# S5 combine: the products go to TensorE one by one, with a negated sine table

## The chip, the cores and the metric

The kernel runs on all 8 cores of one Trainium2 chip, one prompt sequence and 16 sample sequences on each core, with the same weights on every core and no exchange between cores. The metric is the device time of the slowest core in microseconds.

## What is computed

Two layers: an S5 state-space mixer and a gated-convolution mixer, each between two half-step SwiGLU FFNs. The change lies in the S5 mixer, of which the reference computes, for every group of 16 channels and 64 complex states:

```python
bu_re = jnp.einsum('gpc,lgc->lgp', bb_re, ug)
bu_im = jnp.einsum('gpc,lgc->lgp', bb_im, ug)
...
_, _, hs_re, hs_im = lax.associative_scan(_ssm_combine, (a_re, a_im, bu_re, bu_im), axis=0)
y = (jnp.einsum('gcp,lgp->lgc', c_re, hs_re) - jnp.einsum('gcp,lgp->lgc', c_im, hs_im))
y = y.reshape(L, D_MODEL) + d_skip * u
g = jax.nn.gelu(y)
```

The state's step is a complex number of magnitude mag and angle u. The kernel turns the input by -t*u, so that the scan is a real one with factor mag, and turns the result back by +t*u before the projection with C: with g1, g2 the scan's real and imaginary part, h_re = g1*cos - g2*sin and h_im = g1*sin + g2*cos.

## The kernel before

Channels lie on partitions (8 channel tiles `ct`), tokens along the free axis: 2048 prompt tokens and 128 sample tokens, cut into five pieces of 512, 512, 512, 512 and 128 columns. The program is written as a flat list of operations, each with its engine and the keys it reads and writes; each engine runs its own in the order in which they were added, and semaphore waits follow from the keys.

The S5 stage (`stage_s5`) works on 32 pairs of groups (`q`, four to a channel tile), and each pair on the five pieces; buffers alternate with the piece (`st`), tables with the pair (`tp`). For a pair `gen_tables` makes the angles on VectorE (DVE, L722 to L728) and sine and cosine of them on ScalarE (ACT, L730 to L735), in f32 and bf16; `gen_pair_consts` makes two masked input matrices `bpad` and a mask on GpSimd (POOL, L743, L747). Each piece then goes through:

- P1a: two matmuls on TensorE (L792), copied by ACT from PSUM to `pr`, `pi` (L795, L796).
- P1b: on VectorE four multiplies with the tables (L804 to L807, to `q1`..`q4`), then an add and a subtract (L813, L814). For the sample piece these two write `f1`, `f3` (L810, L811), which lie over the buffers `m1`, `m3`.
- P2: two scans on VectorE (L839, L841; for the sample piece L830, L833, L835), the results copied by ACT to bf16 `g1`, `g2` (L843, L844), and four short operations that carry the state on (L864 to L870; sample L851 to L858).
- P3: `m1` = g1*cos (L879) and `m4` = g2*cos (L882) on VectorE, `m2` = g2*sin (L880) and `m3` = g1*sin (L881) on POOL, then on VectorE m1 -= m2 (L883) and m3 += m4 (L884). TensorE adds three products in a PSUM bank (L890, L892 with C, L894 with the skip term), and ACT copies the 32 rows to `rstd` (L898), from which GELU is made after each fourth pair.

The loop over the 160 pieces is software-pipelined: in step i the list gets tables, constants and P1a of piece i+1, then P3 of piece i-2, then P1b of piece i, then P2 of piece i-1. So ACT's queue holds, in a step, `pr`/`pi` of i+1, the copy L898 of i-2, and then `g1`, `g2` of i-1; and VectorE's holds P3, P1b and P2 in this order, in one step of each pair behind L722 to L728.

Of the kernel before, what the change touches and what calls it, by code (L numbers as in the profile page):

```python
# [1123 lines left out]
```

How the kernel before makes its waits and increments, by code:

```python
    def finalize(self):  # L77
# [61 lines left out]
                node.ch = {}  # L139
        cnt = {}
        for e in self.ENGS:
            cnt[e] = {s: i + 1 for i, s in enumerate(sorted(signaled[e]))}
        self.n_sig = {e: len(cnt[e]) for e in self.ENGS}
        dcount = [0] * nds
        for (eng, fn, r, w, dma), (waits, tok) in zip(self.ops, plan):
            E = self.eng[eng]
            for wt in waits:
                if wt[0] == "e":
                    E.wait_ge(sems[wt[1]], cnt[wt[1]][wt[2]])
                else:
                    E.wait_ge(dsems[wt[1]], wt[2])
            ins = fn()
            if dma:
                s = tok[1] % nds
                ins.then_inc(dsems[s], 16)
                dcount[s] += 1
            elif tok[2] in cnt[eng]:
                ins.then_inc(sems[eng], 1)
        sp = self.eng["sp"]
        for s in range(nds):
            if dcount[s]:
                sp.wait_ge(dsems[s], 16 * dcount[s])
```

## Time and profile before

| | us |
|---|---|
| median of 3 runs | 5397.07 (5155.97 to 5398.29) |
| the profiled execution | 5156.02 |
| its span on the slowest core | 5155.0 |
| the eight cores' spans | 5148.1 to 5155.0 |
| last and first L839 (prompt scans of the S5 stage) | 2302.1, 857.9 |

The profile is of one execution. Its page gives busy time by engine; a timeline row is one instruction with its start and duration in us, and in square brackets the idle time of its engine before it with what ended it. TensorE's granted clock is given as a share of 2.4 GHz.

### The profile page before, as it was taken

What the parts mean: (1) busy time and instruction counts of PE and PEld (TensorE: products, weight loads), DVE (VectorE), ACT (ScalarE), POOL (GpSimd) and SP (SyncE); (2) the same over time, 40 slices, a digit from 0 to 9 for tenths busy, and PEclk for the clock granted to TensorE, in tenths of its full rate; (3) what the DMA queues carried; (4) which work ended last, traced back from release to release, by engine and by line L of the source; (5) the groups of instructions that cost most, each with busy time, mean ns of one, the idle gap of its engine ahead of it and who ended that gap; (6) DMA issues with size and microseconds to landing.
All of it is one profiled execution on the core that took longest, in us unless ns stands there. A gap on an engine that the chain in (4) does not pass through costs nothing.

```text
span 5155.0 us, 61981 instructions; the slowest of 8 cores (5148.1 to 5155.0 us)
## 1 busy us (share of the span) xinstructions
PE 3618.6 (70%) x18360; PEld 1673.0 (32%) x18360; DVE 2817.7 (55%) x5477; ACT 1080.2 (21%) x1870; POOL 948.1 (18%) x734
## 2 busy tenths in 40 slices
PE   4999993222222222227799999799998776999994
PEld 2444441000000000003344444344444333444442
DVE  4434337887787787784543434534344375343435
ACT  2111113333333333331211011211112101101111
POOL 0111111333333333331011111011110110111110
PEclk9999996555555555558999999999999888999997
DMA  4222210000000000003122222122221121222221
GB/s 151 66 79 70 74 50 1 0 1 1 0 1 0 0 1 1 0 1 95 45 70 74 72 74 60 50 82 66 80 68 43 50 72 36 70 62 82 66 74 70
DMA packets 334918, 252.25 MB, mean 49 GB/s; under 512 B 7552, under 2 KB 315008, under 8 KB 332544
## 3 DMA queue, kind: packets, MB, share of 16 engines
q1 hardware_dynamic: 334592, 248.28, 16.4%
q8 instruction: 158, 2.59, 0.2%
q14 instruction: 168, 1.38, 0.1%
HBM read 238.65 MB, written 9.61 MB: 48 GB/s over the span
## 4 chain that ended last, share of the span: by engine, by line
PE 62%; DVE 19%; issue 10%; POOL 4%; ACT 3%; DMA 1%; SPq 0%; DVEq 0%; POOLq 0%; ACTq 0%
PE ps L417 41%; PE ps L457 18%; DVE sb_s_A L839 3%; DVE sb_xn L392 2%; POOL sb_s_m L880 1%; PE ps L566 1%; DVE sb_s_m L884 1%; POOL sb_s_m L881 1%; DVE sb_s_q L807 1%; DVE sb_s_m L883 1%; DVE sb_s_q L814 1%; DVE sb_tmp L546 1%; PE ps L372 1%; ACT sb_sq L368 1%; DVE sb_s_ang L726 1%
## 5 line engine op out<-in xcount | busy, mean ns | idle before, releaser
L417 PE MATMUL ps<-sb_xn,sb_wbf 128*128 128x512 bf16 (+1 forms) x11520 | 2136.0, 348 | 173.4 <-DVE sb_xn L392 96.3
L417 PEld LDWEIGHTS ps<-sb_xn,sb_wbf 128*128 128x128 bf16 x11520 | 1033.7, 98 | 1272.9 <-issue 194.3
L441 DVE TENSOR_TENSOR sb_hid<-ps,sb_tmp 128x512 bf16<-128x512 f32 (+1 forms) x640 | 390.7, 612 | 1437.0 <-PE ps L417 1417.1
L457 PE MATMUL ps<-sb_hid,sb_wbf 128*128 128x512 bf16 (+1 forms) x5120 | 946.4, 347 | 0.0
L327 POOL CAST sb_wbf<-sb_stg 128x2048 bf16<-128x2048 f32 x216 | 407.6, 1895 | 2908.2 <-PE ps L417 1846.7
L890 PE MATMUL ps<-sb_s_m,sb_cft_re 128*32 128x512 bf16 (+1 forms) x160 | 83.3, 521 | 1143.4 <-DVE sb_s_m L884 1128.1
L462 DVE SCALAR_TENSOR_TENSOR sb_x<-ps,sb_x 128x512 f32<-128x512 f32 (+1 forms) x1280 | 757.9, 610 | 193.3 <-PE ps L457 140.3
L439 ACT ACTIVATE sb_tmp<-ps 128x512 f32<-128x512 f32 (+1 forms) x640 | 341.2, 533 | 2367.7 <-PE ps L417 2365.7
L457 PEld LDWEIGHTS ps<-sb_hid,sb_wbf 128*128 128x128 bf16 x5120 | 459.3, 98 | 483.3
L890 PEld LDWEIGHTS ps<-sb_s_m,sb_cft_re 128*32 128x32 bf16 x160 | 16.1, 101 | 1262.3 <-issue 1262.3
L880 POOL TENSOR_TENSOR sb_s_m<-sb_s_g,sb_s_sin 128x512 bf16<-128x512 bf16 (+1 forms) x160 | 179.6, 1122 | 965.5 <-ACT sb_s_g L844 543.3
L883 DVE TENSOR_TENSOR sb_s_m<-sb_s_m,sb_s_m 128x512 bf16<-128x512 bf16 (+1 forms) x160 | 141.9, 887 | 101.3 <-POOL sb_s_m L880 100.0
L898 ACT ACTIVATE sb_rstd<-ps 32x512 f32<-32x512 f32 (+1 forms) x160 | 83.8, 524 | 459.0 <-PE ps L894 458.4
L368 ACT ACTIVATE sb_sq<-sb_x 128x2176 fp32r<-128x2176 f32 x56 | 109.7, 2010 | 298.3 <-DVE sb_fence L288 187.5
L881 POOL TENSOR_TENSOR sb_s_m<-sb_s_g,sb_s_sin 128x512 bf16<-128x512 bf16 (+1 forms) x160 | 167.2, 1045 | 0.0
L839 DVE TENSOR_TENSOR_SCAN sb_s_A<-sb_s5s_mag,sb_s5s_cre,sb_s_q 128x512 f32<-128x512 f32 x128 | 164.3, 1283 | 0.0
L841 DVE TENSOR_TENSOR_SCAN sb_s_A<-sb_s5s_mag,sb_s5s_cim,sb_s_q 128x512 f32<-128x512 f32 x128 | 160.9, 1257 | 0.0
L380 DVE RECIPROCAL sb_rstd<-sb_rstd 128x512 f32<-128x512 f32 (+1 forms) x35 | 96.6, 2826 | 96.4 <-ACT sb_rstd L377 96.4
L392 DVE SCALAR_TENSOR_TENSOR sb_xn<-sb_x,sb_gvec,sb_rstd 128x512 bf16<-128x512 f32 (+1 forms) x240 | 141.4, 668 | 0.0
L372 PE MATMUL ps<-sb_sq,sb_onesr 128*128 128x512 f32 x280 | 79.6, 428 | 75.5 <-DVE sb_s5s_t L617 43.1
L843 ACT ACTIVATE sb_s_g<-sb_s_A 128x512 bf16<-128x512 f32 (+1 forms) x160 | 90.5, 565 | 172.8 <-DVE sb_s_A L839 157.5
L792 PE MATMUL ps<-sb_xn,sb_bpad_re 128*128 128x512 bf16 (+1 forms) x160 | 86.9, 543 | 28.8 <-DVE sb_xn L392 28.8
(144 smaller groups left out, 2433.6 us busy)
## 6 DMA issues: line engine op xcount, KB each, us to landing
sb_stg<-w_gu SPq DMA_DIRECT2D x256, 512.0 KB, 5.4
sb_stg<-w_dn SPq DMA_DIRECT2D x64, 1024.0 KB, 5.1
sb_stg<-w_in SPq DMA_DIRECT2D x24, 512.0 KB, 5.2
sb_x<-xT SPq DMA_DIRECT2D x8, 1088.0 KB, 17.9
yT<-sb_x SPq DMA_DIRECT2D x8, 1088.0 KB, 13.0
sb_stg<-w_glu SPq DMA_DIRECT2D x16, 512.0 KB, 5.4
sb_stg<-w_out SPq DMA_DIRECT2D x4, 1024.0 KB, 5.1
sb_stg<-btc_re SPq DMA_DIRECT2D x1, 512.0 KB, 12.2
```

The source lines that it names most:

```text
L327: self.pg.add("pool", lambda: nc.gpsimd.tensor_copy(wbf[:, 0:nelem], stg[:, 0:nelem]), r=[("stg", ss)], w=[("wbf", s)])
L368: pg.add("act", (lambda ct=ct, sl=sl: nc.scalar.activation(sq[:, sl, :], x[:, ct, :], AF.Square)), r=[("x", ct)], w=[("ar", "sq", sl)])
L392: pg.add(eng, (lambda E=E, ct=ct, n0=n0, nsz=nsz: E.scalar_tensor_tensor(xn[:, ct, n0:n0 + nsz], x[:, ct, n0:n0 + nsz], gvec[:, gi, ct:ct ...
L417: ins = nc.tensor.matmul(ps[:, b, 0:nsz], wv[:, h, k, :], rhs_fn(k, n0, nsz), start=(k == 0), stop=(k == KT - 1))
L439: pg.add("act", (lambda bg=bg, tm=tm, nsz=nsz: nc.scalar.activation(tm[:, 0:nsz], ps[:, bg, 0:nsz], AF.Silu)), r=[("ps", bg)], w=[("tmp", t)])
L441: pg.add("dve", (lambda bu=bu, tm=tm, j4=j4, n0=n0, nsz=nsz: nc.vector.tensor_tensor(hid[:, j4, n0:n0 + nsz], ps[:, bu, 0:nsz], tm[:, 0:ns ...
L457: ins = nc.tensor.matmul(ps[:, b, 0:nsz], wv[:, kk % 2, m * 128:(m + 1) * 128], hid[:, kk, n0:n0 + nsz], start=(kk == 0), stop=(kk == 3))
L462: pg.add("dve", (lambda m=m, b=b, n0=n0, nsz=nsz: nc.vector.scalar_tensor_tensor(x[:, m, n0:n0 + nsz], ps[:, b, 0:nsz], 0.5, x[:, m, n0:n0 ...
L839: pg.add("dve", (lambda: V.tensor_tensor_scan(A2[:, 0:csz], mb, A1[:, 0:csz], T["cre"][:, qs], ALU.mult, ALU.add)), r=[pk(st, "q1"), ("s5s ...
L880: pg.add("pool", (lambda: G.tensor_tensor(m2, g2, sw, ALU.mult)), r=[pk(st, "g2"), ks], w=[pk(st, "m2")])
L881: pg.add("pool", (lambda: G.tensor_tensor(m3, g1, sw, ALU.mult)), r=[pk(st, "g1"), ks], w=[pk(st, "m3")])
L883: pg.add("dve", (lambda: V.tensor_tensor(m1, m1, m2, ALU.subtract)), r=[pk(st, "m1"), pk(st, "m2")], w=[pk(st, "m1")])
```

## The change

A third bf16 table for each pair, `nsin16` = -sin, is made by ACT; it lies in one of the FFN's weight buffers, which nothing uses in this stage, and the fence after the stage also covers these buffers. In P3 `m2` is made with it. `m4` is made by POOL instead of VectorE, the subtract and the add are gone, and TensorE accumulates five matmuls instead of three: `m1` and `m2` with the real part of C, `m3` and `m4` with the imaginary part, and the skip term.

```diff
--- before.py
+++ after.py
@@ -247,6 +247,8 @@
                  "cos16": nc.alloc_sbuf_tensor_at("sb_s5_cos16_%d" % st, [128, 512], BF16, offset=o + 4096),
                  "sin16": nc.alloc_sbuf_tensor_at("sb_s5_sin16_%d" % st, [128, 512], BF16, offset=o + 5120),
                  "ang": nc.alloc_sbuf_tensor_at("sb_s5_ang_%d" % st, [128, 512], F32, offset=o + 6144)}
+            d["nsin16"] = nc.alloc_sbuf_tensor_at("sb_s5_nsin16_%d" % st, [128, 512], BF16,
+                                                  offset=self._sb_offset(self.wbf[st]))
             self.s5tab.append(d)
         self.gvec = nc.alloc_sbuf_tensor("sb_gvec", [128, 7, KT], F32)
         self.dvec = nc.alloc_sbuf_tensor("sb_dvec", [128, KT], F32)
@@ -729,6 +731,8 @@
                    r=[ka], w=[ka])
             pg.add("act", (lambda: A.activation(tb["sin32"][:], ang[:], AF.Sin)), r=[ka], w=[tabkey(tp, "sin32")])
             pg.add("act", (lambda: A.activation(tb["sin16"][:], ang[:], AF.Sin)), r=[ka], w=[tabkey(tp, "sin16")])
+            pg.add("act", (lambda: A.activation(tb["nsin16"][:], ang[:], AF.Sin, scale=-1.0)), r=[ka],
+                   w=[("wbf", tp, "nsin")])
             pg.add("act", (lambda: A.activation(ang[:], ang[:], AF.Abs)), r=[ka], w=[ka])
             pg.add("act", (lambda: A.activation(tb["cos32"][:], ang[:], AF.Sin, bias=hp[:], scale=-1.0)),
                    r=[ka, ("halfpi",)], w=[tabkey(tp, "cos32")])
@@ -874,27 +878,26 @@
             ct, q, qi, st, tp, smp, c0, csz, n = (pcd[k] for k in ("ct", "q", "qi", "st", "tp", "smp", "c0", "csz", "n"))
             tb, S, v3, tabv = views(pcd)
             g1, g2, m1, m2, m3, m4 = (v3(S[k][:, 0:csz]) for k in ("g1", "g2", "m1", "m2", "m3", "m4"))
-            cw, sw = tabv(tb["cos16"]), tabv(tb["sin16"])
-            kc, ks = tabkey(tp, "cos16"), tabkey(tp, "sin16")
+            cw, sw, nsw = tabv(tb["cos16"]), tabv(tb["sin16"]), tabv(tb["nsin16"])
+            kc, ks, kn = tabkey(tp, "cos16"), tabkey(tp, "sin16"), ("wbf", tp, "nsin")
             pg.add("dve", (lambda: V.tensor_tensor(m1, g1, cw, ALU.mult)), r=[pk(st, "g1"), kc], w=[pk(st, "m1")])
-            pg.add("pool", (lambda: G.tensor_tensor(m2, g2, sw, ALU.mult)), r=[pk(st, "g2"), ks], w=[pk(st, "m2")])
+            pg.add("pool", (lambda: G.tensor_tensor(m2, g2, nsw, ALU.mult)), r=[pk(st, "g2"), kn], w=[pk(st, "m2")])
             pg.add("pool", (lambda: G.tensor_tensor(m3, g1, sw, ALU.mult)), r=[pk(st, "g1"), ks], w=[pk(st, "m3")])
-            pg.add("dve", (lambda: V.tensor_tensor(m4, g2, cw, ALU.mult)), r=[pk(st, "g2"), kc], w=[pk(st, "m4")])
-            pg.add("dve", (lambda: V.tensor_tensor(m1, m1, m2, ALU.subtract)), r=[pk(st, "m1"), pk(st, "m2")], w=[pk(st, "m1")])
-            pg.add("dve", (lambda: V.tensor_tensor(m3, m3, m4, ALU.add)), r=[pk(st, "m3"), pk(st, "m4")], w=[pk(st, "m3")])
+            pg.add("pool", (lambda: G.tensor_tensor(m4, g2, cw, ALU.mult)), r=[pk(st, "g2"), kc], w=[pk(st, "m4")])
             by = self.bank()
             r0 = 32 * qi
-            hrv, hiv = S["m1"], S["m3"]
 
             def emitc():
-                nc.tensor.matmul(ps[r0:r0 + 32, by, 0:csz], self.cft["re"][:, q, :], hrv[:, 0:csz],
-                                 start=True, stop=False, tile_position=(0, r0))
-                nc.tensor.matmul(ps[r0:r0 + 32, by, 0:csz], self.cft["im"][:, q, :], hiv[:, 0:csz],
-                                 start=False, stop=False, tile_position=(0, r0))
-                return nc.tensor.matmul(ps[r0:r0 + 32, by, 0:csz], self.dm[:, ct, r0:r0 + 32], xn[:, ct, c0:c0 + csz],
-                                        start=False, stop=True, tile_position=(0, r0))
-            pg.add("pe", emitc, r=[pk(st, "m1"), pk(st, "m3"), ("cft", "re"), ("cft", "im"), ("dm", ct), ("xn", ct, n)],
-                   w=[("ps", by)])
+                o = ps[r0:r0 + 32, by, 0:csz]
+                tp_ = (0, r0)
+                nc.tensor.matmul(o, self.cft["re"][:, q, :], S["m1"][:, 0:csz], start=True, stop=False, tile_position=tp_)
+                nc.tensor.matmul(o, self.cft["re"][:, q, :], S["m2"][:, 0:csz], start=False, stop=False, tile_position=tp_)
+                nc.tensor.matmul(o, self.cft["im"][:, q, :], S["m3"][:, 0:csz], start=False, stop=False, tile_position=tp_)
+                nc.tensor.matmul(o, self.cft["im"][:, q, :], S["m4"][:, 0:csz], start=False, stop=False, tile_position=tp_)
+                return nc.tensor.matmul(o, self.dm[:, ct, r0:r0 + 32], xn[:, ct, c0:c0 + csz],
+                                        start=False, stop=True, tile_position=tp_)
+            pg.add("pe", emitc, r=[pk(st, "m1"), pk(st, "m2"), pk(st, "m3"), pk(st, "m4"), ("cft", "re"), ("cft", "im"),
+                                   ("dm", ct), ("xn", ct, n)], w=[("ps", by)])
             pg.add("act", (lambda: A.activation(yv[r0:r0 + 32, c0:c0 + csz], ps[r0:r0 + 32, by, 0:csz], AF.Copy)),
                    r=[("ps", by)], w=[("rstd", n, qi)])
             if pcd["last_of_ct"]:
@@ -940,7 +943,7 @@
                 P1b(pieces[i])
             if 0 <= i - 1 < NPC:
                 P2(pieces[i - 1])
-        self.arena_fence(extra=[("stg", 0), ("stg", 1)])
+        self.arena_fence(extra=[("stg", 0), ("stg", 1), ("wbf", 0), ("wbf", 1)])
         self.cmul_inplace(self.si, "fre", "fim")
         self.dma(self.o_sre_s, self.si["re"][:].rearrange("p a b -> p (a b)"), r=[("si", "re")])
         self.dma(self.o_sim_s, self.si["im"][:].rearrange("p a b -> p (a b)"), r=[("si", "im")])
```

VectorE's queue around P3 of a prompt piece (names: `sb_s5_<buffer>_<st>`), from the last operation of P2 on, before:

```order
L870 SCALAR_TENSOR_TENSOR sb_s5s_cre<-sb_s5_A2_1_62,sb_s5_cos32_0_78,sb_cty1 128x1
L879 TENSOR_TENSOR sb_s5_m1_1_72<-sb_s5_g1_1_70,sb_s5_cos16_0_80 128x512
L882 TENSOR_TENSOR sb_s5_m4_1_75<-sb_s5_g2_1_71,sb_s5_cos16_0_80 128x512
L883 TENSOR_TENSOR sb_s5_m1_1_72<-sb_s5_m1_1_72,sb_s5_m2_1_73 128x512
L884 TENSOR_TENSOR sb_s5_m3_1_74<-sb_s5_m3_1_74,sb_s5_m4_1_75 128x512
L804 TENSOR_TENSOR sb_s5_q1_1_66<-sb_s5_pr_1_64,sb_s5_cos16_0_80 128x512
L805 TENSOR_TENSOR sb_s5_q2_1_67<-sb_s5_pi_1_65,sb_s5_sin16_0_81 128x512
L806 TENSOR_TENSOR sb_s5_q3_1_68<-sb_s5_pi_1_65,sb_s5_cos16_0_80 128x512
L807 TENSOR_TENSOR sb_s5_q4_1_69<-sb_s5_pr_1_64,sb_s5_sin16_0_81 128x512
```

And the same place in VectorE's queue after the change (P3's first line is now L883, P1b begins at L808, P2's scans are L843, L845):

```order
L874 SCALAR_TENSOR_TENSOR sb_s5s_cre<-sb_s5_A2_1_62,sb_s5_cos32_0_78,sb_cty1 128x1
L883 TENSOR_TENSOR sb_s5_m1_1_72<-sb_s5_g1_1_70,sb_s5_cos16_0_80 128x512
L808 TENSOR_TENSOR sb_s5_q1_1_66<-sb_s5_pr_1_64,sb_s5_cos16_0_80 128x512
L809 TENSOR_TENSOR sb_s5_q2_1_67<-sb_s5_pi_1_65,sb_s5_sin16_0_81 128x512
L810 TENSOR_TENSOR sb_s5_q3_1_68<-sb_s5_pi_1_65,sb_s5_cos16_0_80 128x512
L811 TENSOR_TENSOR sb_s5_q4_1_69<-sb_s5_pr_1_64,sb_s5_sin16_0_81 128x512
L817 TENSOR_TENSOR sb_s5_q1_1_66<-sb_s5_q1_1_66,sb_s5_q2_1_67 128x512
L818 TENSOR_TENSOR sb_s5_q3_1_68<-sb_s5_q3_1_68,sb_s5_q4_1_69 128x512
L843 SCALAR_TENSOR_TENSOR sb_s5_A2_0_46<-sb_s5s_mag,sb_s5s_cre,sb_s5_q1_0_50 128x512
```

P1b's six operations stand directly behind m1 now; three operations are gone from between them.

POOL's queue at the end of one P3 and before the next pair's constants, before:

```order
L880 TENSOR_TENSOR sb_s5_m2_1_73<-sb_s5_g2_1_71,sb_s5_sin16_0_81 128x512
L881 TENSOR_TENSOR sb_s5_m3_1_74<-sb_s5_g1_1_70,sb_s5_sin16_0_81 128x512
L743 TENSOR_SCALAR sb_bpad_re1<-sb_btc_re,sb_cst 128x128
L743 TENSOR_SCALAR sb_bpad_im1<-sb_btc_im,sb_cst 128x128
L747 TENSOR_SCALAR sb_magmask1<-sb_cst,sb_s5s_mag 128x128
```

And in POOL's queue after the change:

```order
L884 TENSOR_TENSOR sb_s5_m2_1_73<-sb_s5_g2_1_71,sb_s5_nsin16_0_83 128x512
L885 TENSOR_TENSOR sb_s5_m3_1_74<-sb_s5_g1_1_70,sb_s5_sin16_0_81 128x512
L886 TENSOR_TENSOR sb_s5_m4_1_75<-sb_s5_g2_1_71,sb_s5_cos16_0_80 128x512
L747 TENSOR_SCALAR sb_bpad_re1<-sb_btc_re,sb_cst 128x128
L747 TENSOR_SCALAR sb_bpad_im1<-sb_btc_im,sb_cst 128x128
L751 TENSOR_SCALAR sb_magmask1<-sb_cst,sb_s5s_mag 128x128
```

One multiply, m4, has been added behind m3, ahead of the constants.

## Rows read from the trace of the kernel before

**Rows 1.** The page's busy time, share of the span and instructions, by engine.

```profile
PE 3618.6 (70%) x18360; PEld 1673.0 (32%) x18360; DVE 2817.7 (55%) x5477; ACT 1080.2 (21%) x1870; POOL 948.1 (18%) x734
```

**Rows 2.** Windows: stretch, length, busy us (instructions) by engine, granted clock, DMA.

```profile
1313.16:1321.59 8.43, 1.76 (x5) 0.41 (x5) 7.26 (x18) 2.94 (x6) 2.44 (x2) 0.50 0.00 1
1321.59:1330.18 8.59, 2.40 (x5) 0.41 (x5) 7.42 (x17) 2.25 (x6) 5.58 (x5) 0.50 0.00 0
1330.18:1340.75 10.57, 2.40 (x5) 0.41 (x5) 8.94 (x22) 6.10 (x11) 2.44 (x2) 0.50 0.00 0
1340.75:1348.57 7.82, 2.41 (x5) 0.42 (x5) 6.32 (x20) 3.35 (x8) 3.10 (x4) 0.50 0.00 0
1348.57:1354.53 5.96, 1.44 (x5) 0.36 (x5) 5.71 (x17) 1.54 (x4) 0.04 (x1) 0.50 0.01 3
```

**Rows 3.** Lines kept apart by shape, 900 to 2350: busy, mean ns, idle before.

```profile
L883 DVE TENSOR_TENSOR sb_s_m<-sb_s_m,sb_s_m 128x512 bf16<-128x512 bf16 x124 | 130.5, 1053 | 96.2 <-POOL sb_s_m L880 96.1
L880 POOL TENSOR_TENSOR sb_s_m<-sb_s_g,sb_s_sin 128x128 bf16<-128x128 bf16 x31 | 12.7, 409 | 131.6 <-ACT sb_s_g L844 127.9 <-DVE sb_s_m L879 3.7
```

**Rows 4.** Timeline of the first window: start, us, engine, line, operation.

```profile
1312.77 0.63 ACT L844 ACTIVATE sb_s_g<-sb_s_A 128x512 bf16<-128x512 f32 x1 [0.55 <-DVE sb_cty L864]
...
1313.16 0.43 DVE L879 TENSOR_TENSOR sb_s_m<-sb_s_g,sb_s_cos 128x512 bf16<-128x512 bf16 x1
...
1313.60 1.33 POOL L880 TENSOR_TENSOR sb_s_m<-sb_s_g,sb_s_sin 128x512 bf16<-128x512 bf16 x1 [6.02 <-ACT sb_s_g L844]
...
1314.90 1.14 POOL L881 TENSOR_TENSOR sb_s_m<-sb_s_g,sb_s_sin 128x512 bf16<-128x512 bf16 x1
1315.04 1.28 DVE L883 TENSOR_TENSOR sb_s_m<-sb_s_m,sb_s_m 128x512 bf16<-128x512 bf16 x1 [1.11 <-POOL sb_s_m L880]
1316.25 0.41 DVE L884 TENSOR_TENSOR sb_s_m<-sb_s_m,sb_s_m 128x512 bf16<-128x512 bf16 x1
1316.58 0.41 DVE L804 TENSOR_TENSOR sb_s_q<-sb_s_pr,sb_s_cos 128x512 bf16<-128x512 bf16 x1
...
1316.91 0.58 PE L890 MATMUL ps<-sb_s_m,sb_cft_re 128*32 128x512 bf16 x1 [6.98 <-DVE sb_s_m L884]
...
1317.72 0.63 PE L894 MATMUL ps<-sb_xn,sb_dm 128*32 128x512 bf16 x1
...
1318.45 0.59 ACT L898 ACTIVATE sb_rstd<-ps 32x512 f32<-32x512 f32 x1 [3.94 <-PE ps L894]
1318.59 1.27 DVE L839 TENSOR_TENSOR_SCAN sb_s_A<-sb_s5s_mag,sb_s5s_cre,sb_s_q 128x512 f32<-128x512 f32 x1
...
1320.02 0.63 ACT L843 ACTIVATE sb_s_g<-sb_s_A 128x512 bf16<-128x512 f32 x1 [0.98 <-DVE sb_s_A L839]
...
1321.59 0.42 DVE L879 TENSOR_TENSOR sb_s_m<-sb_s_g,sb_s_cos 128x512 bf16<-128x512 bf16 x1
```

**Rows 5.** Timeline of the third window, which has the angle computation.

```profile
1330.77 1.39 DVE L724 TENSOR_SCALAR sb_s_ang<-sb_s_ang 128x512 f32<-128x512 f32 x1
1331.83 1.33 POOL L881 TENSOR_TENSOR sb_s_m<-sb_s_g,sb_s_sin 128x512 bf16<-128x512 bf16 x1
1332.26 1.45 DVE L726 SCALAR_TENSOR_TENSOR sb_s_ang<-sb_cst,sb_s5s_u,sb_s_ang 128x512 f32<-128x512 f32 x1
1333.82 0.43 DVE L728 TENSOR_SCALAR sb_s_ang<-sb_s_ang 128x512 f32<-128x512 f32 x1
...
1334.34 0.63 ACT L730 ACTIVATE sb_s_sin<-sb_s_ang 128x512 f32<-128x512 f32 x1 [3.88 <-DVE sb_s_ang L728]
...
1337.38 0.29 DVE L810 TENSOR_TENSOR sb_s_f<-sb_s_q,sb_s_q 128x128 f32<-128x128 bf16 x1 [1.25 <-PE ps L894]
...
1338.75 0.59 ACT L898 ACTIVATE sb_rstd<-ps 32x512 f32<-32x512 f32 x1
...
1339.37 0.63 ACT L843 ACTIVATE sb_s_g<-sb_s_A 128x512 bf16<-128x512 f32 x1
```

**Rows 6.** Timeline of ACT in the fourth window.

```profile
1347.09 0.31 ACT L843 ACTIVATE sb_s_g<-sb_s_A 128x128 bf16<-128x128 f32 x1 [0.48 <-DVE sb_s_A L833]
```

## The prediction, made before the changed kernel had run

> **What bounds the kernel now.** Read first the busy shares of the page: TensorE 70%, VectorE 55%, POOL 18% of the span [rows 1]. They mislead here, for the change lies in one stage with a limit of its own, so I read next the windows over one pair of the S5 stage, cut at five neighbouring P3 blocks [rows 2]. One pair (five pieces: four prompt pieces of 512 columns and one sample piece of 128) takes 8.43 + 8.59 + 10.57 + 7.82 + 5.96 = 41.37 us. I call these windows a to e. VectorE is busy for 35.7 us of them and TensorE for 10.4 us at a granted clock of 0.50 (its 1.2 GHz level). The stage has 32 pairs, so 32 x 41.37 = 1324 us hang on VectorE's order.
>
> The timeline of window a [rows 4] shows what VectorE does in P3. It makes m1 (L879, start 0) and m4, waits 1.11 us until POOL's first multiply (L880) has ended, and then its subtract L883 takes 1.28 us, though the add behind it, of the same shape, takes 0.41 us. L883 ends 0.28 us after POOL's second multiply L881 ends. By line and shape, the 124 instructions of L883 with 512 columns took a mean of 1053 ns, with 96.2 us of idle time before them [rows 3]. So I read: a VectorE operation with two SBUF inputs and a POOL multiply don't run side by side, whatever the engines' busy shares say. Window c repeats it with other instructions: the angle computations L724 and L726 take 1.39 and 1.45 us beside POOL's multiplies, L728 behind them 0.43 us [rows 5].
>
> The Trainium skill says it as a rule: in SBUF — State Buffer, Who interferes with whom, a VectorE instruction with two SBUF inputs contends with a GpSimd instruction that reads SBUF, one shared port pair, held for a whole instruction; and Perfetto Trace Analysis, Optimizing Scalar/DVE Operations, adds that offloading between these two might not help. The trace agrees, with 1.28 us against 0.41 us. Counting VectorE's instructions alone, against this rule, the sum would be a gain of some 130 us (the first rival below); by the rule it is about nothing.
>
> **The change, step by step.** (Lines are those of the kernel before.) Removed from VectorE in each piece: m4, the subtract and the add. Added: a third POOL multiply; two matmuls in P3 (five for three); one ACT table per pair (nsin16). No transfer moves; the fence at the end additionally waits for two buffers last read long before it, which costs nothing.
>
> *Window a, VectorE.* Start-to-start of two of its bf16 operations is 0.33 us (L884 to L804), with L879 0.35. After the change VectorE goes from m1 straight on to the six operations of P1b, while POOL runs m2, m3, m4. How two engines that both want the port take turns is seen in window c: L724 was waiting when L880 ended, ran first, and L881 then took 1.33 us where it takes 1.14 undisturbed; L726 was waiting in its turn. So one VectorE operation slips in between two POOL multiplies. POOL: m2 from 0.44 to 1.77 as now, m3 to 3.06, m4 to 4.35 (each 1.33, overlapping by 0.04). VectorE: m1 at 0, q1 at 0.35, q2, q3 and q4 each caught behind one POOL multiply, q4 ending 0.28 after m4 at 4.63, the next start 0.08 before that at 4.55; the two sums take 0.67; the scan L839 starts at 5.22. Now it starts at 1318.59 - 1313.16 = 5.43. VectorE gains 0.2 us of the 1.0 us of instructions taken from it, since the POOL multiply gives 1.29 back.
>
> *Window a, the other chain.* TensorE's P3 now waits for POOL's m4 instead of L884. It starts 0.25 after it (as L890 after L884's end) at 4.60. L890 to L894 start is 0.81 for two, so four steps are 1.65 us, and the last matmul takes 0.63: end 6.88 (now 5.19). ACT's copy of the result (L898) follows 0.10 later at 6.98, and ACT's in-order queue holds g1 and g2 (L843, L844) behind that copy. From copy to g1 is 0.62 (window c, L898 to L843), so g1 starts at 7.60 and not at 6.86, ends at 8.23, and the next L879 can start at 8.33. So a is 8.33, -0.1 us. g2 then ends at about 8.8 and POOL's next multiply starts 0.2 us behind it (L844 to L880: 0.20). The whole ring from m2 to the next m2 is 3.91 + 0.25 + 2.28 + 0.10 + 0.62 + 0.58 + 0.63 + 0.20 = 8.57 us, no shorter than the present window: this new chain sits right on top of VectorE's.
>
> *Window b* ends at L722, which needs no g: -0.2. The bpad constants on POOL come 1.3 us later, still ahead of the piece that uses them.
>
> *Window c* is where it costs. Times from L722's start, 1330.18. POOL's m4 can't run before L726 has ended at 3.53, and then takes 1.14, to about 4.6. L728 now waits for it and ends at 4.9 instead of 4.07. L879 starts at 4.8 and ends at 5.2, five matmuls go from 5.45 to 7.73, and L810 (f1, which overwrites m1) waits for them: 7.85, now 7.20, so +0.65. ACT starts its tables 0.82 later (L730) and has one more, 0.6: g1 (L843) moves from 9.19 to 10.6, and the L879 behind it to 11.34, against 10.57. I take +0.8.
>
> *Window d*: POOL ends at 4.35, TensorE at 6.9, the copy starts at 7.0, and the small g1, now at 1347.09 - 1340.75 = 6.34 [rows 6], starts at 7.6; the next L879 at 7.6 + 0.31 + 0.1 = 8.0, against 7.82: +0.2.
>
> *Window e*: the three operations taken from VectorE are 128 wide; a 128-wide POOL multiply is 0.41 us [rows 3], about as much as they. I take -0.1.
>
> Sum for a pair: -0.1 - 0.2 + 0.8 + 0.2 - 0.1 = +0.6 us. Times 32: +19 us. GELU after every fourth pair waits for the copies of the same chain and is left as it is. Against the profiled execution, 5156.0 us, this gives **5175 us**. The median of the runs shown, 5397.07, lies 4.7% above it, with one of the three at 5155.97; the forecast is for an execution like the profiled one.
>
> **Bounds.** The turns at the port are in the trace only with other instructions, and not for three POOL multiplies in a row, so both ends are taken. Below: no exclusion at all. Then POOL's three multiplies take 3.4 us and the ring is 8.57 - 0.5 = 8.05; a and b get 0.5 shorter, c and d stay, e gets 0.4 shorter: -1.6 us a pair with c's port waits gone too, -51 us, 5105. Above: each of POOL's three turns costs 0.2 us more than in window c and ACT's steps as much: +2.0 a pair on top of +0.6, +83 us, 5240.
>
> **The rivals.**
> *The work is simply taken away.* If POOL's multiply hides behind VectorE's other work, the three operations save 3 x 0.33 = 1.0 us in each of 128 prompt pieces: -128 us, 5028. For it speaks that POOL is idle most of the time. Against it speak L883's 1.28 us, and the ring of 8.57 us, which by itself allows no more than the lower bound above. 4%.
> *POOL loses its turns.* VectorE goes first more than once; the point from which this decides is m4 starting only after 5.22, when the scans (1.27 us each, also with two SBUF inputs) begin. m4 then ends some 2.5 us later, and TensorE, the copy and g1 with it: +2.5 us in a, b and d, 32 x 7.5 = +240 us, 5415. Against it: L881 came after one VectorE operation, not two. 6%.
> *TensorE's clock rises.* The stage now has seven matmuls a piece for five and runs at 0.50. At the upper level five matmuls take about 1.2 us and not 2.3: a and b -0.2 each, c about -0.3, d -0.2, e -0.2, -35 us, 5121. Against it: no window of rows 2 has more than 0.50, and TensorE stays idle for more than half. 10%.
> *The likeliest*, ring and port as worked out: 80%, its own range 5105 to 5240.
>
> **How the numbers follow.** The range 5105 to 5240 is the likeliest's own and holds the clock case too; 90% by the cases, of which I leave one in ten to turns dearer than my bounds, so 8 in 10. 2%, about what a measurement of this kernel can tell from no change, is 103 us: 5053 to 5259. Only the first two rivals leave this band, plus a little for sizes beyond the bounds: faster 0.05, same 0.88, slower 0.07.
>
> **What would show it.** Right: POOL with three multiplies of about 1.3 us back to back; q2, q3, q4 at 1.2 to 1.3 us in place of L883; no idle VectorE behind m1; the copy into rstd followed at once by g1; window a near 8.3 us and c near 11.4. Wrong: q operations at 0.42 us beside a running POOL multiply (the port doesn't exclude them), a scan much over 1.3 us or m4 behind it (POOL loses turns), granted clock above 0.50 in the stage.

## The result, and the profile after

The changed kernel takes 5182.8 us at the median of ten runs; measured beside the kernel before, it takes 1.0051 of its time (95% interval 1.0037 to 1.0064), so it is half a per cent slower, by 26 us. Some executions of either kernel ran with one die or both at a lower clock and took some per cent longer, the median of 5397.07 among them; all comparisons here leave these out, and the kernel before then stands at 5156 to 5157 us.

The page's busy time by engine, of the kernel after:

```profile
PE 3726.1 (72%) x18680; PEld 1716.0 (33%) x18680; DVE 2881.4 (56%) x4997; ACT 1086.4 (21%) x1902; POOL 1172.8 (23%) x894
```

POOL is busy for 1172.8 us against 948.1 [rows 1]. VectorE has 480 instructions fewer and is busy for 2881.4 us against 2817.7, 64 us more. Fewer instructions, more busy time: this is the result in one row.

The windows over one pair, a to e, have the columns of [rows 2] and are cut at the same places, the P3 blocks, with L883 in the place of L879 and L724 in that of L722:

```profile
1319.76:1328.27 8.51, 2.62 (x7) 0.70 (x7) 8.21 (x15) 2.66 (x6) 3.96 (x3) 0.50 0.01 2
1328.27:1336.53 8.26, 3.26 (x7) 0.78 (x7) 8.21 (x13) 2.05 (x6) 7.59 (x6) 0.50 0.00 0
1336.53:1347.88 11.35, 3.26 (x7) 0.70 (x7) 8.70 (x19) 6.80 (x12) 4.11 (x3) 0.50 0.00 0
1347.88:1355.88 8.00, 3.26 (x7) 0.70 (x7) 7.15 (x16) 2.36 (x6) 3.80 (x3) 0.50 0.00 0
1355.88:1361.65 5.77, 1.66 (x7) 0.58 (x7) 5.71 (x14) 2.49 (x6) 1.53 (x3) 0.50 0.00 0
```

The pair takes 41.89 us against 41.37. Windows c and d have grown (10.57 to 11.35, 7.82 to 8.00), a hardly (8.43 to 8.51), and b and e have become shorter (8.59 to 8.26, 5.96 to 5.77). The granted clock is 0.50 in all five windows of this pair, with seven matmuls in each instead of five. It is not so in the whole stage; that is taken up with the rivals below. The lines kept apart by shape, 900 to 2375 us, show who shares the SBUF port (columns as in rows 3):

```profile
L885 POOL TENSOR_TENSOR sb_s_m<-sb_s_g,sb_s_sin 128x512 bf16<-128x512 bf16 x124 | 171.2, 1380 | 0.0
L886 POOL TENSOR_TENSOR sb_s_m<-sb_s_g,sb_s_cos 128x512 bf16<-128x512 bf16 x124 | 165.3, 1333 | 0.0
L884 POOL TENSOR_TENSOR sb_s_m<-sb_s_g,sb_s_nsin 128x512 bf16<-128x512 bf16 x124 | 157.0, 1266 | 528.3 <-ACT sb_s_g L848 514.7 <-ACT sb_s_pr L799 13.5
...
L810 DVE TENSOR_TENSOR sb_s_q<-sb_s_pi,sb_s_cos 128x512 bf16<-128x512 bf16 x122 | 142.8, 1170 | 0.0
L809 DVE TENSOR_TENSOR sb_s_q<-sb_s_pi,sb_s_sin 128x512 bf16<-128x512 bf16 x122 | 139.5, 1143 | 0.0
L811 DVE TENSOR_TENSOR sb_s_q<-sb_s_pr,sb_s_sin 128x512 bf16<-128x512 bf16 x122 | 139.4, 1143 | 0.0
```

Of P1b's four multiplies the last three take 1.14 to 1.17 us each; before, P1b's first one took 0.41 [rows 4]. The subtract (L883 of the kernel before), which was the one operation of P3 and P1b that took so long, 1.05 us [rows 3], is gone. The timeline of window a:

```profile
1319.76 0.42 DVE L883 TENSOR_TENSOR sb_s_m<-sb_s_g,sb_s_cos 128x512 bf16<-128x512 bf16 x1
...
1320.10 0.42 DVE L808 TENSOR_TENSOR sb_s_q<-sb_s_pr,sb_s_cos 128x512 bf16<-128x512 bf16 x1
1320.14 1.38 POOL L884 TENSOR_TENSOR sb_s_m<-sb_s_g,sb_s_nsin 128x512 bf16<-128x512 bf16 x1 [4.25 <-ACT sb_s_g L848]
1320.43 1.38 DVE L809 TENSOR_TENSOR sb_s_q<-sb_s_pi,sb_s_sin 128x512 bf16<-128x512 bf16 x1
...
1321.49 1.33 POOL L885 TENSOR_TENSOR sb_s_m<-sb_s_g,sb_s_sin 128x512 bf16<-128x512 bf16 x1
1321.73 1.37 DVE L810 TENSOR_TENSOR sb_s_q<-sb_s_pi,sb_s_cos 128x512 bf16<-128x512 bf16 x1
1322.78 1.33 POOL L886 TENSOR_TENSOR sb_s_m<-sb_s_g,sb_s_cos 128x512 bf16<-128x512 bf16 x1
1323.02 1.37 DVE L811 TENSOR_TENSOR sb_s_q<-sb_s_pr,sb_s_sin 128x512 bf16<-128x512 bf16 x1
1324.31 0.41 DVE L817 TENSOR_TENSOR sb_s_q<-sb_s_q,sb_s_q 128x512 bf16<-128x512 bf16 x1
...
1324.46 0.58 PE L893 MATMUL ps<-sb_s_m,sb_cft_re 128*32 128x512 bf16 x1 [7.34 <-DVE sb_s_q L811]
...
1324.98 1.27 DVE L843 TENSOR_TENSOR_SCAN sb_s_A<-sb_s5s_mag,sb_s5s_cre,sb_s_q 128x512 f32<-128x512 f32 x1
...
1326.12 0.63 PE L897 MATMUL ps<-sb_xn,sb_dm 128*32 128x512 bf16 x1
...
1326.85 0.59 ACT L901 ACTIVATE sb_rstd<-ps 32x512 f32<-32x512 f32 x1 [5.80 <-PE ps L897]
...
1327.46 0.63 ACT L847 ACTIVATE sb_s_g<-sb_s_A 128x512 bf16<-128x512 f32 x1
...
1328.00 0.62 ACT L848 ACTIVATE sb_s_g<-sb_s_A 128x512 bf16<-128x512 f32 x1
1328.27 0.42 DVE L883 TENSOR_TENSOR sb_s_m<-sb_s_g,sb_s_cos 128x512 bf16<-128x512 bf16 x1 [0.24 <-ACT sb_s_g L847]
```

Two things are to be seen. First, L809, L810 and L811 each begin just after a POOL multiply has begun and end about 0.3 us after it has ended. Second, the order of L901, L847, L848 and L883: ACT copies the P3 result at 1326.85 and only then g1, at 1327.46, and L883 waits for g1 (0.24 us). The releaser beside L893 is VectorE's L811, since that ended last; in the code the five matmuls wait for m1 to m4 alone, and in window b the profile puts the same wait down to POOL's L886. The timeline of window c:

```profile
1339.21 1.18 DVE L730 TENSOR_SCALAR sb_s_ang<-sb_s_ang 128x512 f32<-128x512 f32 x1
1340.08 1.33 POOL L886 TENSOR_TENSOR sb_s_m<-sb_s_g,sb_s_cos 128x512 bf16<-128x512 bf16 x1
1340.32 1.37 DVE L883 TENSOR_TENSOR sb_s_m<-sb_s_g,sb_s_cos 128x512 bf16<-128x512 bf16 x1
...
1342.04 0.58 PE L893 MATMUL ps<-sb_s_m,sb_cft_re 128*32 128x512 bf16 x1 [5.92 <-DVE sb_s_q L809]
...
1344.51 0.29 DVE L814 TENSOR_TENSOR sb_s_f<-sb_s_q,sb_s_q 128x128 f32<-128x128 bf16 x1 [2.28 <-PE ps L897]
...
1345.44 0.59 ACT L901 ACTIVATE sb_rstd<-ps 32x512 f32<-32x512 f32 x1
...
1346.29 0.63 ACT L847 ACTIVATE sb_s_g<-sb_s_A 128x512 bf16<-128x512 f32 x1 [0.27 <-DVE sb_s_A L843]
...
1347.88 0.42 DVE L883 TENSOR_TENSOR sb_s_m<-sb_s_g,sb_s_cos 128x512 bf16<-128x512 bf16 x1
```

L883 runs beside POOL's third multiply L886 and takes 1.37 us; m1 ends at 1341.69, the five matmuls at 1344.33, and L814 has waited 2.28 us for them (L810 of the kernel before: 1.25, [rows 5]).

### The profile page after: what moved, and what is told of

Its sections match the earlier page's. It is cut to its first block, busy times and chain, and to the rows that moved or that the text cites. A ratio compares the mean times of both kernels' runs of the same rounds, so it can differ in the third digit from the quotient of the medians.

```text
span 5181.2 us, 61972 instructions; the slowest of 8 cores (5177.1 to 5181.2 us)
## 1 busy us (share of the span) xinstructions
PE 3726.1 (72%) x18680; PEld 1716.0 (33%) x18680; DVE 2881.4 (56%) x4997; ACT 1086.4 (21%) x1902; POOL 1172.8 (23%) x894
## 3 DMA queue, kind: packets, MB, share of 16 engines
q14 instruction: 162, 1.33, 0.1%
## 4 chain that ended last, share of the span: by engine, by line
PE 65%; DVE 18%; issue 10%; ACT 3%; POOL 3%; DMA 1%; SPq 0%; DVEq 0%; ACTq 0%; POOLq 0%
PE ps L419 41%; PE ps L459 18%; DVE sb_s_A L843 3%; DVE sb_s_q L811 2%; DVE sb_s_q L809 2%; DVE sb_xn L394 2%; DVE sb_s_m L883 1%; PE ps L568 1%; DVE sb_tmp L548 1%; ACT sb_sq L370 1%; DVE sb_s_ang L728 1%; PE ps L893 1%; PE ps L374 1%; POOL sb_tmp L918 1%; DVE sb_s_q L808 1%
## 5 line engine op out<-in xcount | busy, mean ns | idle before, releaser
L893 PE MATMUL ps<-sb_s_m,sb_cft_re 128*32 128x512 bf16 (+1 forms) x160 | 82.8, 518 | 1062.3 <-POOL sb_s_m L886 569.4
L893 PEld LDWEIGHTS ps<-sb_s_m,sb_cft_re 128*32 128x32 bf16 x160 | 16.1, 100 | 1171.7 <-issue 1171.7
L884 POOL TENSOR_TENSOR sb_s_m<-sb_s_g,sb_s_nsin 128x512 bf16<-128x512 bf16 (+1 forms) x160 | 177.1, 1107 | 772.6 <-ACT sb_s_g L848 534.7
L901 ACT ACTIVATE sb_rstd<-ps 32x512 f32<-32x512 f32 (+1 forms) x160 | 83.9, 524 | 625.3 <-PE ps L897 624.7
L885 POOL TENSOR_TENSOR sb_s_m<-sb_s_g,sb_s_sin 128x512 bf16<-128x512 bf16 (+1 forms) x160 | 193.7, 1211 | 0.0
L886 POOL TENSOR_TENSOR sb_s_m<-sb_s_g,sb_s_cos 128x512 bf16<-128x512 bf16 (+1 forms) x160 | 187.6, 1173 | 0.0
L843 DVE TENSOR_TENSOR_SCAN sb_s_A<-sb_s5s_mag,sb_s5s_cre,sb_s_q 128x512 f32<-128x512 f32 x128 | 163.4, 1276 | 0.0
L845 DVE TENSOR_TENSOR_SCAN sb_s_A<-sb_s5s_mag,sb_s5s_cim,sb_s_q 128x512 f32<-128x512 f32 x128 | 161.1, 1259 | 0.0
L810 DVE TENSOR_TENSOR sb_s_q<-sb_s_pi,sb_s_cos 128x512 bf16<-128x512 bf16 (+1 forms) x160 | 155.1, 970 | 0.0
L811 DVE TENSOR_TENSOR sb_s_q<-sb_s_pr,sb_s_sin 128x512 bf16<-128x512 bf16 (+1 forms) x160 | 152.7, 955 | 0.0
L809 DVE TENSOR_TENSOR sb_s_q<-sb_s_pi,sb_s_sin 128x512 bf16<-128x512 bf16 (+1 forms) x160 | 151.9, 949 | 0.1
```

The costliest lines, as they stand in the source:

```text
L809: pg.add("dve", (lambda: V.tensor_tensor(q2, pi, sw, ALU.mult)), r=[pk(st, "pi"), ks], w=[pk(st, "q2")])
L811: pg.add("dve", (lambda: V.tensor_tensor(q4, pr, sw, ALU.mult)), r=[pk(st, "pr"), ks], w=[pk(st, "q4")])
L843: pg.add("dve", (lambda: V.tensor_tensor_scan(A2[:, 0:csz], mb, A1[:, 0:csz], T["cre"][:, qs], ALU.mult, ALU.add)), r=[pk(st, "q1"), ("s5s ...
L886: pg.add("pool", (lambda: G.tensor_tensor(m4, g2, cw, ALU.mult)), r=[pk(st, "g2"), kc], w=[pk(st, "m4")])
```

## The experiments

All runs stand beside runs of the kernel before on the same chip. The theory to be tested is the prediction's: a VectorE operation and a POOL multiply exclude each other ("port"), and behind this stands the chain of POOL, TensorE and ACT. Its rival in the first runs is "count": only VectorE's own instructions and its waits for POOL cost time. "A pair" below is the mean over the 23 pairs without GELU, the first and the last pair left out, worked out from the starts of the first angle operation and of m1 in each timeline: 41.18 us for the kernel before (a to e: 8.46, 8.60, 10.53, 7.72, 5.87), 41.76 for the changed one (8.39, 8.28, 11.30, 8.01, 5.79).

**What one POOL multiply costs.** The kernel before, with one more POOL multiply in P3 behind m3, into a buffer `dum` of its own (its allocation and the longer fence are left out here):

```diff
+ pg.add("pool", (lambda: G.tensor_tensor(dum, g2, cw, ALU.mult)), r=[pk(st, "g2"), kc], w=[("wbf", tp, "dum")])
```

> The kernel before with one more POOL multiply in each piece (g2*cos into a buffer that nobody reads), behind m3; all else as before, so nothing waits for it but the order of POOL's queue. It measures what one POOL multiply costs here. 'Port': L884 is caught behind it, P1b starts 1.1 us later in a, b and d, +0.8 in c, +0.3 in e: +4.5 us a pair, +144 us, about 5300. 'Count': POOL has room, 0 us, about 5156.

Measured: 5279 us, ratio 1.0258 (1.0208 to 1.0307), +124 us; a pair 45.05, +3.9 us, with +1.0 in a, +1.1 in b, +0.7 in c, +1.0 in d and +0.1 in e. "Port" had +4.5 and 5300 us, "count" 5156. In its timeline (L887 and L888 are the subtract and the add, L885 the multiply that nobody reads):

```profile
1308.01 1.28 DVE L887 TENSOR_TENSOR sb_s_m<-sb_s_m,sb_s_m 128x512 bf16<-128x512 bf16 x1 [1.11 <-POOL sb_s_m L882]
1308.98 1.32 POOL L885 TENSOR_TENSOR sb_s_dum<-sb_s_g,sb_s_cos 128x512 bf16<-128x512 bf16 x1
1309.22 1.37 DVE L888 TENSOR_TENSOR sb_s_m<-sb_s_m,sb_s_m 128x512 bf16<-128x512 bf16 x1
1310.51 0.41 DVE L806 TENSOR_TENSOR sb_s_q<-sb_s_pr,sb_s_cos 128x512 bf16<-128x512 bf16 x1
```

The add is caught behind a multiply whose result it doesn't use, and takes 1.37 us. "Count" falls: a POOL multiply that nothing waits for costs about 1 us of VectorE's time in each prompt piece.

**The fold without the move.** The changed kernel, with m4 back on VectorE:

```diff
- pg.add("pool", (lambda: G.tensor_tensor(m4, g2, cw, ALU.mult)), ...)
+ pg.add("dve", (lambda: V.tensor_tensor(m4, g2, cw, ALU.mult)), ...)
```

> The changed kernel with m4 = g2*cos back on VectorE: POOL makes m2 and m3 as before, the subtract and add stay folded into five matmuls. Theory 'port' (a VectorE operation with two SBUF inputs and a POOL multiply exclude each other, one VectorE operation slipping in between two POOL multiplies): in a prompt window m1 and m4 run at 0 and 0.35, q1 and q2 are each caught behind one POOL multiply, the scan starts at 4.6 us and not at 5.43 as before: -0.8 us in windows a, b and d, +0.2 in c (five matmuls), -0.3 in e, -2.6 us a pair, 32 pairs: -83 us, about 5073. Rival 'count' (POOL's work lies beside VectorE's, only VectorE's own instructions and its waits for POOL count; the changed kernel lost its gain to the longer chain POOL, TensorE, ACT): two operations and the 1.1 us wait gone from each prompt piece and the chain short again: -5.5 us a pair, -175 us, about 4980.

Measured: 5081.7 us, ratio 0.9857 (0.9838 to 0.9876), -74 us; a pair 38.76, -2.4 us (a -0.8, b -0.8, c +0.3, d -0.9, e -0.1). "Port" had 5073, "count" 4980. The fold by itself is worth 74 us; what lost it in the change was the third multiply on POOL.

**The move without the fold.** The kernel before, with m4's "dve" made "pool", the subtract and the add kept.

> The kernel before with only m4 moved from VectorE to POOL; subtract, add and three matmuls stay. 'Port': the subtract is caught behind m3, the add waits for m4's end at about 4.35 and P1b starts at about 4.8 instead of 3.42: +1.3 in a, b and d, +0.8 in c, +0.4 in e, +5 us a pair, +160 us, about 5316; the fold alone was -74, so the two halves of the change together (+27) are not their sum (+86): part of the fold's worth in the changed kernel is that P1b runs in the gaps between POOL's multiplies. Rival 'count': one operation less on VectorE, but the add waits for POOL's third multiply: +0.8 in a, b and d, about 5230.

Measured: 5281 us, ratio 1.0241 (1.0222 to 1.0261), +124 us. This is between the two forecasts (5230 and 5316), and nearer the port's. It equals the third POOL multiply above (+124) within their intervals, though here VectorE has one operation less. The halves of the change give +124 and -74, together +50, and the change itself +26; that they don't add up was expected, the size was not (+86 against +50), since I had the move alone dearer than it is.

**All four products on VectorE**, with the fold (the changed kernel, m1, m3, m2, m4 in this order):

```diff
- pg.add("pool", (lambda: G.tensor_tensor(m2, g2, nsw, ALU.mult)), ...)
- pg.add("pool", (lambda: G.tensor_tensor(m3, g1, sw, ALU.mult)), ...)
- pg.add("pool", (lambda: G.tensor_tensor(m4, g2, cw, ALU.mult)), ...)
+ pg.add("dve", (lambda: V.tensor_tensor(m3, g1, sw, ALU.mult)), ...)
+ pg.add("dve", (lambda: V.tensor_tensor(m2, g2, nsw, ALU.mult)), ...)
+ pg.add("dve", (lambda: V.tensor_tensor(m4, g2, cw, ALU.mult)), ...)
```

> The changed kernel with all four products on VectorE (m1, m3, m2, m4 in this order), POOL makes none; five matmuls. 'Port': ten VectorE operations at 0.33 us before the scan, which starts at 3.37 us instead of 5.43: -2.06 in a, b and d; in c the angle operations lose their waits and L810 comes at about 6.35 instead of 7.20: -0.85; e -0.4; -7.4 us a pair, -238 us, about 4918. The angle operations take 0.43 and 0.75 us and no TENSOR_TENSOR of 512 columns more than 0.45 us. Rival 'count': VectorE has as many operations as before and only loses the wait of 1.1 us: -3.5 us a pair, -110 us, about 5045.

Measured: 4922.4 us, ratio 0.9548 (0.9529 to 0.9567), -233 us ("port" had 4918, "count" 5045); a pair 33.79 (a 6.43, b 6.33, c 9.81, d 5.63, e 5.59), -7.4 us. VectorE's timeline in window c:

```profile
1375.03 0.43 DVE L726 TENSOR_SCALAR sb_s_ang<-sb_s_ang 128x512 f32<-128x512 f32 x1
1375.56 0.75 DVE L728 SCALAR_TENSOR_TENSOR sb_s_ang<-sb_cst,sb_s5s_u,sb_s_ang 128x512 f32<-128x512 f32 x1
...
1376.76 0.42 DVE L883 TENSOR_TENSOR sb_s_m<-sb_s_g,sb_s_cos 128x512 bf16<-128x512 bf16 x1
...
1380.84 0.29 DVE L814 TENSOR_TENSOR sb_s_f<-sb_s_q,sb_s_q 128x128 f32<-128x128 bf16 x1 [2.11 <-PE ps L897]
```

The angle operations take 0.43 and 0.75 us, against 1.39 and 1.45 in [rows 5]. L726 here (L724 there) reads one tensor only: not only operations with two inputs are caught behind POOL, as the prediction put it. What is left in c is L814's wait for TensorE, 2.11 us.

**The same without the fold**: the kernel before with m2 and m3 on VectorE.

> The kernel before with m2 and m3 made on VectorE (m1, m3, m2, m4), subtract and add kept, three matmuls, no third table: the port alone without the fold. 'Port': twelve VectorE operations, the scan starts at 4.04 us: -1.39 in a, b and d, -1.1 in c, -0.1 in e, -5.4 us a pair, -172 us, about 4984. 'Count': two operations more and 1.1 us of wait less in each piece: -1.3 us a pair, -40 us, about 5115. Against the run with the fold this tells what the fold is worth by itself: 66 us by 'port'.

Measured: 4988 us, ratio 0.9675 (0.9647 to 0.9703), -167 us ("port" had 4984, "count" 5115); a pair 36.04, -5.1 us. So the fold is worth 66 us with POOL out of the way, and 74 us with POOL's two multiplies left as they were.

**The copy behind g1 and g2.** The changed kernel, with ACT's copy of the P3 result added to the list after P2 of the same step (P3 hands it back as a function; only before a GELU it stays where it was):

```diff
-            if i - 2 >= 0:
-                P3(pieces[i - 2])
+            cpo = P3(pieces[i - 2]) if i - 2 >= 0 else None
...
                 P2(pieces[i - 1])
+            if cpo is not None:
+                cpo()
```

> The changed kernel with ACT's copy of the P3 result put behind g1 and g2 of the same step in ACT's queue (for the last piece before a GELU it stays where it was). Nothing else moves. Theory 'ring' (beside the port, the chain POOL m4, five matmuls, copy, g1 sets windows a and d of the changed kernel): L883 no longer waits for L847; a goes from 8.51 to about 8.25, d from 8.00 to about 7.6, c and e stay: -0.7 us a pair, -23 us against the changed kernel's 5182, about 5159. Rival 'port alone': the copy never held anything, 5182.

Measured: 5144 us, ratio 0.9972 (0.9957 to 0.9988), -39 us against the changed kernel. A pair is 40.64: a 8.21 (-0.2), d 7.44 (-0.6), e 5.56 (-0.2), b 8.26 and c 11.16 (-0.1). The chain was real, and dearer than the 23 us that I had for it: with nothing but this order turned round, the changed kernel is a little faster than the kernel before.

**Own buffers for f1 and f3.** The changed kernel, with

```diff
- d["f1"] = nc.alloc_sbuf_tensor_at("sb_s5_f1_%d" % st, [128, NS], F32, offset=o + 4096 + 8 * 1024)
+ d["f1"] = nc.alloc_sbuf_tensor_at("sb_s5_f1_%d" % st, [128, NS], F32, offset=off0 + 32768 + st * 1024)
```

and the same for f3, with keys of their own in place of those of m1 and m3.

> The changed kernel with f1 and f3 of the sample piece in buffers of their own instead of over m1 and m3, so that L814 no longer waits for the five matmuls of the piece two before (a wait of 70.9 us over 31 pairs). If that wait alone sets window c, it gives 2.3 us a pair: -74 us, about 5108. If ACT sets it nearly as much, as my step for window c has it (six tables from L730's end on, two copies and the copy of P3 stand before g1 in ACT's queue, ready only at 9.5 us of the window), g1 moves up by no more than 0.2 us and the next L883 by about 1.0: -32 us, about 5150.

Measured: 5154 us; the ratio of this set is too wide to use (1.0022, 0.9961 to 1.0082), so the windows decide: c 10.38 against 11.30, -0.9 us, the other four within 0.02. The timeline shows what took the wait's place:

```profile
1337.52 0.43 DVE L883 TENSOR_TENSOR sb_s_m<-sb_s_g,sb_s_cos 128x512 bf16<-128x512 bf16 x1 [1.25 <-ACT sb_s_g L847]
```

L883 now waits 1.25 us for g1: ACT was the second limit of c, as the prediction's step had it.

**Both edits.**

> The changed kernel with both edits of the two runs before. If ACT's queue is the second limit of window c, the two edits give more together there than apart: g1 moves up by the copy's 0.6 us more; c -1.6, a -0.3, d -0.4: -2.3 us a pair, -74 us, about 5108. If they only add: -55 us, about 5127.

Measured: 5118 us, ratio 0.9922 (0.9899 to 0.9944), -65 us; a pair 39.95. Window c is 10.33, as with the own buffers alone (10.38): the late copy did not move g1 there. In ACT's queue the six tables and the two copies of P1a still stand ahead of g1, and L883 waits 1.46 us for it. The two edits nearly add up (-39 and -29 make -68), and my -1.6 in c was wrong: it is -1.0.

**The table.** The changed kernel with no third table; m2 is made with the plain sine and multiplied with a negated real part of C, which is made once:

```diff
- pg.add("act", (lambda: A.activation(tb["nsin16"][:], ang[:], AF.Sin, scale=-1.0)), r=[ka], w=[("wbf", tp, "nsin")])
+ pg.add("dve", (lambda: V.tensor_scalar(self.ncre[:], self.cft["re"][:], -1.0, None, ALU.mult)), r=[("cft", "re")], w=[("wbf", 0, "nc")])
```

> The changed kernel with the negated real part of C made once instead of a negated sine table for each pair: one ACT operation of 0.6 us less in window c. My step for c had the table as part of what moves g1 (0.6 us). Since L847 in fact started 0.1 us after the scan it waits for, with ACT free 0.2 us earlier, the table should be worth next to nothing in the changed kernel: 0 to -0.1 us a pair, 5178 to 5182. If it is worth its length, -0.6 us a pair: 5163.

Measured: 5184 us, ratio 1.0054 (1.0035 to 1.0073), the changed kernel's time; a pair 41.81. The third table costs nothing there.

**A version that beats both.** All products on VectorE, the fold, own buffers, the late copy and the negated C.

> What the runs so far point to: all four products on VectorE, five matmuls, f1 and f3 with buffers of their own, the copy behind g1 and g2, and no third table: a negated real part of C is made once, before the first pair, and m2 is multiplied with it. Against the fold with all products on VectorE (4922): window c loses VectorE's wait of 2.1 us, and ACT's queue is 0.5 + 0.6 us shorter ahead of g1, so that it follows: -2.1 us a pair, -67 us, about 4855.

> The kernel with all products on VectorE, own buffers for f1 and f3, the late copy and the negated C once more, since its four executions lay between 4884 and 5168 and gave no interval: at most 4884 again, its profiled cores 4843 to 4883; a ratio of 0.945 to 0.948 to the kernel before.

Measured: 4884 and then 4852.7 and 4853.1 us, the last two beside 5156.7; a ratio of 0.941, from too few executions to give an interval. The 4855 expected for the first measurement is what the second gave, and its ratio is below the 0.945 to 0.948 expected for it. A pair is 31.67 us (6.44, 6.33, 7.64, 5.68, 5.59): c, 9.81 with the plain fold on VectorE, has lost 2.2 us, as forecast.

## Why the prediction was right or wrong

**The forecast** was 5175 us against an execution of 5156.0, +19; measured was 5182.8, +26. The mechanism held. But the time before was given as 5397.07, and beside that number 5175 reads as a gain of 4%, which is not there: the kernel is slower. The prediction named the difference and put its sum on the profiled execution; a reader who took its one number against the median would have taken the wrong sign. The forecast should have been given as a ratio, 1.0037, which the measured interval (1.0037 to 1.0064) has at its very edge. The prediction's 4.7% between that median and the forecast is against 5156.0 too; against 5175 it is 4.3%.

**The port** [rows 4, 5] was right, in the order of the turns: POOL's multiplies at 1.33 us, one VectorE operation caught behind each (1.38, 1.37, 1.37), the scan at 5.22 of the window both forecast and measured (1324.98 - 1319.76). Four runs confirm it, within 10 us for three (5073, 4918 and 4984 forecast; 5081.7, 4922.4 and 4988 measured) and at 5279 for 5300, while "count" misses each of the four by 100 us or more. The price of the move alone (5316 forecast, 5281 measured) was too high by 35 us, and no run tells why.

**The chain POOL, TensorE, ACT** was right in its order and nearly in its times: P3's matmuls from 4.70 (forecast 4.60), the copy at 7.09 (6.98), g1 at 7.70 (7.60), L883 at 8.51 (8.33). The ring of 8.57 us from one m2 to the next took 8.74 there (1320.14 to 1328.88). Turning the order round gave 39 us back.

**Windows**, change for a pair, forecast and mean measured: a -0.1 and -0.07, b -0.2 and -0.32, c +0.8 and +0.77, d +0.2 and +0.29, e -0.1 and -0.08; together +0.6 and +0.58. In c the agreement is partly luck. The +0.8 was taken from ACT's queue with the added table in it, and L814's wait had given only +0.65. In the trace L847 started 0.1 us after the scan, with ACT free before it, and the run without the table takes the same time: L814's wait made the whole +0.77, and the table was worth nothing. The turns in c were others too: VectorE's L726 went free (0.43 us), and L728, L730 and m1 were caught, where the prediction had the three angle operations caught and m1 free. The five matmuls' end, 7.80, is close to the 7.73 forecast all the same.

**The failed term** is "GELU after every fourth pair waits for the copies of the same chain and is left as it is". It put at nothing what GELU's waits add, and with the factor 32 it gave the last pair the price of an inner one. The stage from the first angle operation to the fence took 1487.4 us before (846.01 to 2333.39) and 1514.3 after (844.85 to 2359.16), +26.9, where 32 pairs at +0.58 make 18.6. The seven pairs with a GELU inside became 1.4 us longer each (61.5 to 62.8, means). Their windows a to d changed as in the other pairs; the window with the GELU grew by 0.8 us, where e became 0.1 shorter. There P1b of the next piece stands behind GELU in VectorE's queue, so VectorE has nothing else to do, and the sample piece's three POOL multiplies and five matmuls lie bare: from m1 of that piece to GELU's first operation it took 1.93 us before and 2.69 after, means of the seven. One of them before:

```profile
1019.97 0.21 DVE L879 TENSOR_TENSOR sb_s_m<-sb_s_g,sb_s_cos 128x128 bf16<-128x128 bf16 x1
...
1021.88 0.63 ACT L911 ACTIVATE sb_tmp<-sb_rstd 128x512 f32<-128x512 f32 x1
```

and after, with 2.81 us for 1.91:

```profile
1021.11 0.23 DVE L883 TENSOR_TENSOR sb_s_m<-sb_s_g,sb_s_cos 128x128 bf16<-128x128 bf16 x1 [0.53 <-ACT sb_s_g L847]
...
1022.19 0.40 POOL L886 TENSOR_TENSOR sb_s_m<-sb_s_g,sb_s_cos 128x128 bf16<-128x128 bf16 x1
...
1022.84 0.27 PE L893 MATMUL ps<-sb_s_m,sb_cft_re 128*32 128x128 bf16 x1 [1.88 <-POOL sb_s_m L886]
...
1023.92 0.63 ACT L914 ACTIVATE sb_tmp<-sb_rstd 128x512 f32<-128x512 f32 x1
```

The end, from the last pair's first angle operation to the fence, became 3.9 us longer (78.1 to 82.0). It has the waits of window c once more without the angle work that hid part of them:

```profile
2325.60 0.29 DVE L814 TENSOR_TENSOR sb_s_f<-sb_s_q,sb_s_q 128x128 f32<-128x128 bf16 x1 [4.78 <-PE ps L897]
...
2336.83 0.23 DVE L883 TENSOR_TENSOR sb_s_m<-sb_s_g,sb_s_cos 128x128 bf16<-128x128 bf16 x1 [2.81 <-ACT sb_s_g L847]
```

At the same places the kernel before waits 1.25 and 0.63 us. The two windows that hold these waits grew by 1.4 and 1.5 us (8.66 to 10.07, 6.34 to 7.87).

So 23 x 0.58 + 7 x 1.4 + 3.9 = 27.0 us, against 26.9 measured; the first pair, in which the pipeline fills, is unchanged (31.81 and 31.83). I had costed the end of a pipeline, and the stops at GELU, with the price of its middle. That these pieces lie bare is read from the timelines; no run takes them away.

**The rivals.** That the work is simply taken away fell with the rows of L809 to L811. That POOL loses its turns didn't happen: m4 starts before the scans of its step in every step but one. The exception is the last prompt piece's, which has no P1b before the scans.

That the clock rises did happen, against the prediction's 10%, but without its price. Over the stage (stretch and columns as in rows 2), before and after:

```profile
850.00:2330.00 1480.00, 329.61 (x792) 65.01 (x792) 1174.73 (x2825) 551.55 (x1039) 529.39 (x490) 0.50 0.00 0
850.00:2355.00 1505.00, 437.50 (x1112) 108.76 (x1112) 1239.31 (x2345) 555.21 (x1067) 753.48 (x650) 0.54 0.00 0
```

The mean of 0.54 comes from 33 short stretches at the upper level, 113 us together, where the kernel before has none. Each began within 1.4 us of the start of the last of seven matmuls, P3's five and P1a's two, that ran one behind the other. In 22 of the 33 no matmul began, and none met P3's matmuls in windows a to d; P3 of a sample piece met the other 11. A window e that met one took 5.76 us and not 5.80 (means), a window with a GELU 26.78 and not 26.89, by my estimate under 1 us in all. The prediction's -35 us needed the upper level in P3 of the long pieces.

## What to carry to other kernels

Before work is moved from VectorE to POOL, look for a VectorE row that is three times as long as its like while POOL runs: a POOL multiply of 128x512 bf16 then cost VectorE about 1 us here, and the same multiply on VectorE 0.33 us, whatever POOL's busy share. When a product is folded into PSUM, don't move its makers to POOL for it, and look at who waits for the last one: the wait moves to TensorE, and from there into the queue of the engine that empties PSUM. Cost the ends of a software pipeline apart from its middle.
